# Attention with bare exponentials: the rows out of the value product are scaled by transposed inverse sums

## The chip, the cores and the metric

The kernel runs on one core of one Trainium2 chip. The metric is the time on the device of one launch, in microseconds (us); the smaller the better. TensorE (PE) multiplies matrices, VectorE (DVE), ScalarE (ACT) and GpSimd (POOL) work elementwise, SyncE (SP) issues most transfers.

## The reference

One encoder layer is applied to a prompt of 256 tokens and a sample of 1024 tokens, with model width 1024. Its attention has 8 heads of width 64 and merges three dilated windows; this equals one softmax over all keys with a bias that holds the logarithm of how many windows contain a key, and -1e30 where none does:

```
s = (q @ k.T) / 8 + rel_bias + log(count)          # float32
p = exp(s - max(s)); den = sum(p)
attn = (p / den) @ v
x = LN(alpha * x + concat(attn, gmlp) @ W_out)
x = LN(alpha * x + ExpertChoiceMoE(x))             # 16 SwiGLU experts, d_ff 2816
```

Matmuls whose results decide the routing are done in parts: a high part rounded to the fast 32-bit matmul type (fp32r) and a low part, the rest.

## The kernel before, in words

The stages follow one another: input projection (to about 315 us of the span), attention (to about 520 us), output projection with the first layer norm and the router (to about 692 us), and the experts (to the end). The change touches the attention alone.

Attention is a loop over 32 rounds, written out by hand on each engine; four rounds make a head, and a round treats two tiles of 128 queries of the sample against all 1024 keys. The prompt's two query tiles are one "short" tile for each head, scored in the second of its four rounds (`short_scored_in`, L324). Below, r0 to r3 are the rounds of a head. Engines read their queues in order and meet only by semaphores. In round R:

- PE: `scores(R)` (L666): four matmuls for the high parts (L676), the short scores in r1 (L687, L688), four pairs of matmuls for the low parts (L694). Then `values(R-2)` (32 matmuls, L717), in r0 `short_values` (L728), in r3 the transposes of the short tile, and in every round those of the two tiles of round R-1 (`turn_probs`, L698, 8 transposes for a tile, L702).
- VectorE: `add_bias` (L1331) takes scores out of PSUM, adds the bias and finds the row's maximum (L1328). `normalise_probs` (L1351) takes the reciprocal of the row's sum (L1358) and multiplies the exponentials by it in place (L1361). `attended` (L1364) copies the value product into `attT` (L1368). The order is: bias of tile 0, normalise tile 1 of round R-1, bias of tile 1, in r2 normalise the short tile, in r1 the short bias, then `attended` of round R-2, then normalise tile 0 of round R.
- ScalarE: exponential of tile 0 with its row sum (`exponent`, L1035), copies of the transposed tiles out of PSUM (`probs_copy`, L1027), exponential of tile 1, in r1 the short exponentials (L1043), and `split_high` (L1017): the fp32r high parts of the next head's k and q (64x1024 in r0 and r1, two of 64x256 in r2).
- GpSimd subtracts each high part from its k or q (L1692), and SP then moves the parts to where the next head's matmuls read them (L488).

PSUM has 8 banks of 512 columns. Six of them form three pairs, which the score tiles and the transposed tiles use in turn (`pair_uses`, L335); each use waits for the one three before it: scores must have been taken by VectorE, transposed tiles by ScalarE (`pair_free`, L652). Bank 6 is for value products, bank 7 for short scores. There are two buffers for scored tiles and four for exponentials.

At the end of the stage VectorE and ScalarE split W_out into parts (`wout_low`, `wout_high`), and the first matmuls of the output projection wait for them one by one (L759).

Of the kernel before, what the change touches and what calls it, by code (L numbers as in the profile page):

```python
# [15 lines left out]
P = 128  # L16
# [78 lines left out]
def build(nc, a, outs):  # L95
# [10 lines left out]
    with ExitStack() as ctx:  # L106
# [47 lines left out]
        q_again = [place(f"q_again{i}", at, L_SAMPLE // 2, dt=F32R) for i, at in enumerate((3840, 29952))]  # L154
        wout = place("wout_raw", 43008, KT, D)
# [84 lines left out]
        s_soft = sem("probs_normalised")  # L240
# [82 lines left out]

        def short_scored_in(R):  # L324
            return 0 <= R < ROUNDS and R % PAIRS == SHORT_ROUND

        def scores_done(R):

            h, r = divmod(R, PAIRS)
            return (PAIRS + 1) * h + r + 1 + (r >= SHORT_ROUND)  # L330

        def short_scores_done(h):
            return (PAIRS + 1) * h + SHORT_ROUND + 1
# [226 lines left out]
        def _(pe):  # L560
# [91 lines left out]
            def pair_free(use):  # L652

                if use in used_before:
                    what, n = used_before[use]
                    pe.wait_ge(s_scored if what == "scores" else s_ptc, n + 1)
                return bank_pair[use]
# [8 lines left out]
            def scores(R):  # L666

                h, r = divmod(R, PAIRS)
                if r == 0:
                    parts_ready(h, 1)  # L670
                first = [0, 0]
                for i in range(2):
                    first[i] = pair_free(("scores", tile_no(R, i)))
                    q0 = (2 * r + i) * P
                    for c in range(2):
                        nc.tensor.matmul(psum[:, first[i] + c, :], q_parts[h % 2][:, q0:q0 + P],  # L676
                                         k_high[h % 2][:, c * 512:c * 512 + 512], start=True, stop=False)
                if r == SHORT_ROUND:
                    parts_ready(h, 0)
                    if h < 2:  # L680
                        pe.wait_ge(s_zero, h + 1)
                    if h:
                        pe.wait_ge(s_scored, short_no(h - 1) + 1)
                    for j in range(PT):
                        q0 = parts_col(j * P)
                        out, q = psum[:, 7, j * L_PROMPT:(j + 1) * L_PROMPT], q_parts[h % 2][:, q0:q0 + P]
                        nc.tensor.matmul(out, q, k_high[h % 2][:, OF_PIECE[0]], start=True, stop=False)  # L687
                        last = nc.tensor.matmul(out, q, k_low[h % 2][:, OF_PIECE[0]], start=False, stop=True)  # L688
                    last.then_inc(s_qk, 1)
# [6 lines left out]
                last.then_inc(s_qk, 1)  # L696

            def turn_probs(n, blocks):  # L698
                pe.wait_ge(s_soft, n + 1)
                b = pair_free(("turned", n))  # L700
                for k in range(blocks):
                    last = nc.tensor.transpose(psum[:, b + k // 4, k % 4 * P:(k % 4 + 1) * P], probs[n % 4][:, k * P:(k + 1) * P], ident)  # L702
                last.then_inc(s_pt, 1)

            def values(R):

                h = R // PAIRS
                tiles = tile_no(R, 0), tile_no(R, 1)
                pe.wait_ge(s_ptc, tiles[1] + 1)
                bank = value_bank(R)  # L710
                if bank == 6:
                    pe.wait_ge(s_att, taken_out[group_of[tiles[0]]])
                else:
                    pe.wait_ge(s_scored, short_no(HEADS - 1) + 1)
                for k in range(KT):
                    for i in range(2):
                        last = nc.tensor.matmul(psum[HD * i:HD * i + HD, bank, 0:P], v_rows[:, S_TILE + k, h * HD:(h + 1) * HD],  # L717
                                                probsT[tiles[i] % 4][:, k, :], start=k == 0, stop=k == KT - 1)
                last.then_inc(s_pv, 1)

            def short_values(h):
                n = short_no(h)
                pe.wait_ge(s_ptc, n + 1)
                if h == HEADS - 1:
                    pe.wait_ge(s_att, taken_out[group_of[n]])
                for k in range(PT):
                    for j in range(PT):
                        last = nc.tensor.matmul(psum[HD * j:HD * j + HD, 6, P:2 * P], v_rows[:, k, h * HD:(h + 1) * HD],  # L728
                                                probsT[n % 4][:, PT * j + k, :], start=k == 0, stop=k == PT - 1)
                last.then_inc(s_pv, 1)  # L730

            for R in range(ROUNDS):
                scores(R)
# [213 lines left out]
        def _(act):  # L947
# [69 lines left out]
            def split_high(h, step):  # L1017

                what, piece = HIGH_STEPS[step]
                c0, cn = PIECES[piece]  # L1020
                here = halves(h)[0]
                if h >= 2 and step == 0:
                    act.wait_ge(s_qk, (PAIRS + 1) * (h - 1))
                src = (q_tile(h // 2) if what == "q" else kT[:, h // 2, :])[here, c0:c0 + cn]
                nc.scalar.copy((q_parts if what == "q" else k_high)[h % 2][here, OF_PIECE[piece]], src).then_inc(s_kq, 1)

# [8 lines left out]
            def exponent(n):  # L1035
                act.wait_ge(s_scored, n + 1)
                if n >= 4:
                    act.wait_ge(s_pt, n - 3)
                col = n % 4 * 2
                nc.scalar.activation(probs[n % 4][:, :], scored[:, n % 2, :], ACT.Exp, bias=nmx[:, col:col + 1],  # L1040
                                     scale=-1.0, accum_out=den[:, col:col + 1]).then_inc(s_probs, 1)

            def short_exponents(h):  # L1043
                n = short_no(h)
                act.wait_ge(s_scored, n + 1)
                if n >= 4:
                    act.wait_ge(s_pt, n - 3)
                for j in range(PT):
                    col, cols = n % 4 * 2 + j, slice(j * L_PROMPT, (j + 1) * L_PROMPT)
                    ins = nc.scalar.activation(probs[n % 4][:, cols], scored[:, n % 2, cols], ACT.Exp, bias=nmx[:, col:col + 1],  # L1050
                                               scale=-1.0, accum_out=den[:, col:col + 1])
                ins.then_inc(s_probs, 1)

# [40 lines left out]

            act.wait_ge(s_wout, 32)
# [132 lines left out]
        def _(dve):  # L1228
# [122 lines left out]
            def normalise_probs(n, parts):  # L1351

                width = (L_SAMPLE, L_PROMPT)[parts - 1]
                dve.wait_ge(s_probs, n + 1)
                if n >= 2:
                    dve.wait_ge(s_soft, n - 1)
                r = rden[:, n % 2 * 2:n % 2 * 2 + parts]
                link(nc.vector.reciprocal(r, den[:, n % 4 * 2:n % 4 * 2 + parts]))  # L1358
                for j in range(parts):
                    pr = probs[n % 4][:, j * width:(j + 1) * width]  # L1360
                    ins = nc.vector.tensor_scalar(pr, pr, r[:, j:j + 1], None, ALU.mult)  # L1361
                ins.then_inc(s_soft, 1)

            def attended(h, first_tile, group, bank, c0):  # L1364
                dve.wait_ge(s_pv, group + 1)
                for i in range(2):
                    t0 = (first_tile + i) * P
                    nc.vector.tensor_copy(attT[HD * (h % 2):HD * (h % 2) + HD, h // 2, t0:t0 + P],  # L1368
                                          psum[HD * i:HD * i + HD, bank, c0:c0 + P]).then_inc(s_att, 1)
# [11 lines left out]
            def long_attended(R):  # L1381
                attended(R // PAIRS, S_TILE + 2 * (R % PAIRS), group_of[tile_no(R, 0)], value_bank(R), 0)

            def short_attended(h):
                attended(h, 0, group_of[short_no(h)], 6, P)
# [26 lines left out]
            normalise_probs(tile_no(ROUNDS - 1, 1), 1)  # L1412
# [375 lines left out]
```

## Time and profile before

| | us |
|---|---|
| median of 3 runs (lowest, highest) | 2731.94 (2727.18, 2734.06) |
| the profiled execution's own time | 2726.64 |
| its span, first to last instruction | 2724.8 |
| busy: PE, weight loads, DVE, ACT, POOL | 2635.3, 2060.4, 1841.1, 1556.5, 228.5 |
| attention stage, about | 315 to 520 |

The profile is of one execution. Busy time is a sum over instructions; matmuls overlap their neighbours, so PE at 97% isn't PE without waits. The mean granted clock of TensorE is 0.989 of its full 2.4 GHz, and 1.00 in every stretch of the attention stage.

### The profile page before, as it was taken

The numbers are of one execution on the slowest core, as the hardware profiler recorded it, in microseconds if no ns is written. First come the engines' busy times: TensorE is split into PE (matmuls) and PEld (weight loads), VectorE is DVE, ScalarE is ACT, GpSimd is POOL, SyncE is SP. The second block draws the span as 40 slices with busy tenths as digits, with TensorE's granted clock in tenths as the row PEclk, the third lists the DMA queues.
The fourth block names the chain that finished last, engine by engine and source line by source line (L and its number), as shares of the span: only waits on it lengthen the run. The fifth ranks groups of instructions, "written<-read, shape, count | busy, mean of one in ns | idle before, by whom it ended". The sixth has DMA issues, their size and how long they took to land.

```text
span 2724.8 us, 49556 instructions
## 1 busy us (share of the span) xinstructions
PE 2635.3 (97%) x20658; PEld 2060.4 (76%) x20658; DVE 1841.1 (68%) x2227; ACT 1556.5 (57%) x1989; POOL 228.5 (8%) x217
## 2 busy tenths in 40 slices
PE   8999999996799999999999999999999999999997
PEld 8898777774677777777777777777777777777765
DVE  4331388757777677767766776777677667767788
ACT  3102488621566666666666666666666666666663
POOL 0100132000000000000000000000001000000044
PEclk9999999998899999999999999999999999999998
DMA  5100233334679788878768797888787687878895
GB/s 187 32 32 25 72 86 110 102 117 154 227 278 314 272 285 298 307 269 321 273 258 300 284 315 267 285 294 304 273 321 280 257 296 282 310 272 285 299 338 210
DMA packets 299003, 646.50 MB, mean 237 GB/s; under 512 B 22899, under 2 KB 72499, under 8 KB 298739
## 3 DMA queue, kind: packets, MB, share of 16 engines
q1 hardware_dynamic: 288124, 610.95, 62.1%
q0 software_dynamic: 9024, 26.87, 3.6%
q10 hardware_dynamic: 1632, 5.51, 0.5%
q8 instruction: 164, 2.69, 0.4%
q14 instruction: 59, 0.48, 0.0%
HBM read 607.34 MB, written 26.28 MB: 233 GB/s over the span
## 4 chain that ended last, share of the span: by engine, by line
PE 90%; DVE 6%; issue 2%; ACT 1%; DMA 0%; POOL 0%; DVEq 0%; SPq 0%; ACTq 0%; POOLq 0%
PE banks L903 17%; PE banks L580 14%; PE banks L860 12%; PE banks L861 12%; PE banks L862 12%; PE banks L879 11%; PE banks L916 5%; DVE w_parts L1253 2%; PE banks L702 1%; PE banks L891 1%; PE banks L717 1%; DVE scored L1328 1%; ACT probs L1040 1%; PE banks L676 0%; PE banks L830 0%
## 5 line engine op out<-in xcount | busy, mean ns | idle before, releaser
L1253 DVE TENSOR_TENSOR w_parts<-raw_units,w_parts 128x1024 fp32r<-128x1024 f32 x1056 | 1273.0, 1226 | 445.4 <-ACT w_parts L1197 410.5
L1197 ACT CAST w_parts<-raw_units 128x1024 fp32r<-128x1024 f32 x1056 | 1101.9, 1052 | 543.7 <-PE banks L862 262.0
L860 PE MATMUL banks<-w_parts,xs_parts 128*128 128x512 f32 x1408 | 562.6, 400 | 4.7 <-DVE w_parts L1253 4.0
L861 PE MATMUL banks<-w_parts,xs_parts 128*128 128x512 f32 x1408 | 549.9, 391 | 0.0
L862 PE MATMUL banks<-w_parts,xs_parts 128*128 128x512 f32 x1408 | 549.6, 390 | 0.0
L903 PE MATMUL banks<-w_parts,h_parts 128*128 128x512 f32 x2112 | 498.3, 393 | 0.8 <-DVE w_parts L1253 0.8
L903 PEld LDWEIGHTS banks<-w_parts,h_parts 128*128 128x128 f32 x2112 | 391.4, 188 | 90.9 <-issue 10.0
L860 PEld LDWEIGHTS banks<-w_parts,xs_parts 128*128 128x128 f32 x1408 | 264.7, 188 | 82.9 <-issue 25.5
L879 PE MATMUL banks<-raw_units,xs_short 128*32 128x256 f32 (+1 forms) x6144 | 317.5, 362 | 0.0
L862 PEld LDWEIGHTS banks<-w_parts,xs_parts 128*128 128x128 f32 x1408 | 264.8, 188 | 56.9
L861 PEld LDWEIGHTS banks<-w_parts,xs_parts 128*128 128x128 f32 x1408 | 265.2, 188 | 51.2
L879 PEld LDWEIGHTS banks<-raw_units,xs_short 128*32 128x32 f32 x6144 | 188.5, 110 | 124.1 <-issue 22.5
L1722 POOL DMA_INDIRECT acc_rows<-ys,idx x15 | 31.1, 2074 | 1687.1 <-ACT ys_prompt L1179 1687.1
L580 PE MATMUL banks<-x_parts,win_parts 128*128 128x512 f32 (+1 forms) x864 | 165.7, 354 | 0.0
L580 PEld LDWEIGHTS banks<-x_parts,win_parts 128*128 128x128 f32 x864 | 142.8, 189 | 22.7
L916 PE MATMUL banks<-raw_units,h_short 128*32 128x256 f32 x2816 | 158.6, 380 | 0.0
L916 PEld LDWEIGHTS banks<-raw_units,h_short 128*32 128x32 f32 x2816 | 88.3, 110 | 63.4 <-issue 8.5
L1152 ACT ACTIVATE silu_gate_short<-banks 128x128 f32<-128x128 f32 x96 | 22.2, 266 | 191.2 <-PE banks L879 191.2
L580 PE MATMUL banks<-win_parts,x_parts 128*128 128x256 f32 x960 | 117.6, 284 | 0.0
L580 PEld LDWEIGHTS banks<-win_parts,x_parts 128*128 128x128 f32 x960 | 115.7, 192 | 0.2 <-issue 0.2
L1575 DVE TENSOR_TENSOR hidden_short<-silu_gate_short,banks 128x128 f32<-128x128 f32 x96 | 23.5, 272 | 117.3 <-ACT silu_gate_short L1152 117.3
L1328 DVE CUSTOM_DVE_ANT_0 scored<-banks,relT 128x1024 f32<-128x1024 f32 (+1 forms) x80 | 83.4, 1058 | 19.8 <-PE banks L694 16.3
(207 smaller groups left out, 2119.8 us busy)
## 6 DMA issues: line engine op xcount, KB each, us to landing
raw_units<-in_w_gate SPq DMA_DIRECT2D x352, 512.0 KB, 8.8
raw_units<-in_w_up SPq DMA_DIRECT2D x352, 512.0 KB, 9.7
raw_units<-in_w_down SPq DMA_DIRECT2D x352, 512.0 KB, 8.0
win_raw<-in_w_in SPq DMA_DIRECT2D x10, 1024.0 KB, 5.3
relT<-rel_bias SPq DMA_DIRECT2D x8, 960.0 KB, 4.5
x_rows<-x SPq DMA_DIRECT2D x10, 512.0 KB, 2.6
acc_rows<-ax SPq DMA_DIRECT2D x10, 512.0 KB, 2.8
fin<-acc_rows POOLq DMA_DIRECT2D x10, 512.0 KB, 8.0
```

Source lines behind the costliest of these rows:

```text
L580: last = nc.tensor.matmul(out, w_of(wp), x_of(xp), start=first and n == 0, stop=last_one and n == 2)
L702: last = nc.tensor.transpose(psum[:, b + k // 4, k % 4 * P:(k % 4 + 1) * P], probs[n % 4][:, k * P:(k + 1) * P], ident)
L860: nc.tensor.matmul(out, xs_parts[:, HI, k, :], w_hi, start=k == 0, stop=False)
L861: nc.tensor.matmul(out, xs_parts[:, LO, k, :], w_hi, start=False, stop=False)
L862: last = nc.tensor.matmul(out, xs_parts[:, HI, k, :], w_lo, start=False, stop=k == KT - 1)
L879: last = nc.tensor.matmul(psum[32 * g:32 * g + 32, short_bank(e, c), 0:n // 2].rearrange("p (j f) -> p j f", j=2), xs_short[:, k, e % 4 * ...
L903: last = nc.tensor.matmul(psum[:, pair(e, NC)[half], :], h_parts[:, h_part, f, :], w_parts[:, w_part, slot, half * 512:half * 512 + 512], ...
L916: last = nc.tensor.matmul(psum[32 * g:32 * g + 32, short_bank(e, NC), 0:QUARTER], h_short[:, f, :], raw[:, (e * UNITS + GU_UNITS + f) % RI ...
L1197: nc.scalar.copy(w_parts[:, HI, n % SPLIT, :], raw[:, n % RING, :]).then_inc(s_hi, 1)
L1253: return nc.vector.tensor_tensor(out, whole, high.bitcast(F32), ALU.subtract)
L1328: return nc.vector.tensor_tensor_reduce(out=scored[:, n % 2, cols], in0=src, in1=relT[h % 2][:, lo:hi + 1][:, ::-1], scale=1.0, scalar=3e3 ...
L1722: pool.indirect_dma_start(acc_d, rows_at(0, e, P), ys, None, compute_op=ALU.add).then_inc(s_scat, 16)
```

## The change

VectorE no longer multiplies the exponentials. They are transposed as they are, so the value product comes out unscaled. For each round, VectorE takes the reciprocals of both tiles' row sums, each broadcast over 64 columns, into a 128x128 tile; PE transposes it into bank 7; ScalarE copies it to SBUF; and `attended` becomes a multiplication of the value product with it. The short tile gets the same treatment with buffers of its own. The casts of `split_high` move from ScalarE to VectorE, where they stand last in a round. The short scores move behind the long tiles' low parts, and on PE each round begins with the transpose of the inverses of round R-2. Row sums have fixed columns by round parity, so `exponent` waits for the inverses of round R-2.

```diff
             def turn_probs(n, blocks):
-                pe.wait_ge(s_soft, n + 1)
+                pe.wait_ge(s_probs, n + 1)
...
+            def turn_inverse(R):
+                pe.wait_ge(s_inv, R + 1)
+                if R:
+                    pe.wait_ge(s_over, R)
+                if short_scored_in(R - 2):
+                    pe.wait_ge(s_over_p, (R - 2) // PAIRS + 1)
+                if short_scored_in(R + 1):
+                    pe.wait_ge(s_scored, short_no((R + 1) // PAIRS) + 1)
...
+                nc.tensor.transpose(psum[:, inverse_bank(R), 0:P], inv_den, ident).then_inc(s_turned, 1)
...
             def scores(R):
...
                 last.then_inc(s_qk, 1)
+                if r == SHORT_ROUND:
...
+                    if R >= 2:
+                        pe.wait_ge(s_over, R - 1)
...          # the four short matmuls of L687 and L688, from ahead of the low parts
...
             for R in range(ROUNDS):
+                if short_scored_in(R - 3):
+                    turn_short_inverse((R - 3) // PAIRS)
+                if R >= 2:
+                    turn_inverse(R - 2)
                 scores(R)
...
+            turn_short_inverse(HEADS - 1)
+            turn_inverse(ROUNDS - 2)
             short_values(HEADS - 1)
             turn_probs(tile_no(ROUNDS - 1, 0), KT)
             turn_probs(tile_no(ROUNDS - 1, 1), KT)
             values(ROUNDS - 2)
+            turn_inverse(ROUNDS - 1)
             values(ROUNDS - 1)
...
             def exponent(n):
...
+                if round_of(n) >= 2:
+                    act.wait_ge(s_inv, round_of(n) - 1)
...
+            def over_copy(R):
+                act.wait_ge(s_turned, R + 1)
+                if R:
+                    act.wait_ge(s_att, taken_out[group_of[tile_no(R - 1, 0)]] + 2)
+                nc.scalar.copy(over_den, psum[:, inverse_bank(R), 0:P]).then_inc(s_over, 1)
...          # in round R on ScalarE, ahead of everything else
+                if short_scored_in(R - 3):
+                    over_short_copy((R - 3) // PAIRS)
+                if R >= 2:
+                    over_copy(R - 2)
                 if R < ROUNDS:
                     exponent(tile_no(R, 0))
...
-                if R // PAIRS + 1 < HEADS:
-                    for step in HIGH_AT.get(R % PAIRS, ()):
-                        split_high(R // PAIRS + 1, step)
...          # behind the last exponentials, ahead of the splits of W_out
+            over_copy(ROUNDS - 1)
...
+            def invert(R):
+                dve.wait_ge(s_probs, tile_no(R, 1) + 1)
+                nc.vector.reciprocal(inv_den.rearrange("p (i c) -> p i c", c=HD),
+                                     den[:, 2 * (R % 2):2 * (R % 2) + 2].unsqueeze(2).to_broadcast([P, 2, HD])).then_inc(s_inv, 1)
...
+            def attended(h, first_tile, group, bank, c0, scale):
                 dve.wait_ge(s_pv, group + 1)
                 for i in range(2):
...
+                    nc.vector.tensor_tensor(attT[HD * (h % 2):HD * (h % 2) + HD, h // 2, t0:t0 + P], psum[rows, bank, c0:c0 + P],
+                                            scale[rows, :], ALU.mult).then_inc(s_att, 1)
...
             for R in range(ROUNDS):
                 add_bias(R, 0)
-                if R >= 1:
-                    normalise_probs(tile_no(R - 1, 1), 1)
                 add_bias(R, 1)
-                if short_scored_in(R - 1):
-                    normalise_probs(short_no((R - 1) // PAIRS), PT)
...          # short bias, attended of R - 2 as before
-                normalise_probs(tile_no(R, 0), 1)
+                if short_scored_in(R - 1):
+                    invert_short((R - 1) // PAIRS)
+                if R >= 1:
+                    invert(R - 1)
+                if R // PAIRS + 1 < HEADS:
+                    for step in HIGH_AT.get(R % PAIRS, ()):
+                        split_high(R // PAIRS + 1, step)
```

## Rows read from the trace of the kernel before

**Rows 1.** Busy time by stretch, one head: stretch, its length, then PE, PEld, DVE, ACT, POOL, clock.
```profile
418.92:443.95 25.03, 23.96 (x242) 18.98 (x241) 21.92 (x51) 21.36 (x34) 7.54 (x10) 1.00 0.37 96
```

**Rows 2.** The chain in order of time, r0 into r1: start, us, what.
```profile
413.10 0.93 PE banks L676 x4
414.03 0.66 PE banks L694 x4
414.69 1.90 PE banks L717 x32
416.59 0.43 PE banks L728 x8
417.02 1.90 PE banks L702 x16
418.92 0.96 PE banks L676 x4
...
420.36 0.66 PE banks L694 x4
```

**Rows 3.** Timeline of PE: start, us, instruction, idle before it and who ended it.
```profile
412.86 1.17 PE L676 MATMUL banks<-k_high,q_parts 128*128 128x512 f32 x4
...
418.68 1.21 PE L676 MATMUL banks<-k_high,q_parts 128*128 128x512 f32 x4
...
424.77 1.19 PE L676 MATMUL banks<-k_high,q_parts 128*128 128x512 f32 x4
...
430.49 1.56 PE L676 MATMUL banks<-k_high,q_parts 128*128 128x512 f32 x4
...
437.07 1.06 PE L702 MATMUL banks<-ident,probs 128*128 128x128 f32 x8 [0.79 <-DVE nmx L1328]
437.89 1.17 PE L676 MATMUL banks<-k_high,q_parts 128*128 128x512 f32 x4
```

**Rows 4.** Timeline of DVE, r2 into r3, columns as in rows 3.
```profile
430.54 1.64 DVE L1361 TENSOR_SCALAR probs<-probs,rden 128x256 f32<-128x256 f32 x2
...
435.70 1.21 DVE L1328 CUSTOM_DVE_ANT_0 scored<-banks,relT 128x1024 f32<-128x1024 f32 x1
```

**Rows 5.** Groups of DVE instructions by shape: busy us, mean ns of one, idle before.
```profile
L1328 DVE CUSTOM_DVE_ANT_0 scored<-banks,relT 128x1024 f32<-128x1024 f32 x64 | 77.9, 1218 | 19.8 <-PE banks L694 16.3 <-ACT probs L1040 3.1
...
L1361 DVE TENSOR_SCALAR probs<-probs,rden 128x1024 f32<-128x1024 f32 x64 | 51.2, 800 | 2.3
L1368 DVE COPY attT<-banks 64x128 f32<-64x128 f32 x80 | 23.0, 287 | 3.1 <-PE banks L717 1.1
...
L1575 DVE TENSOR_TENSOR hidden_short<-silu_gate_short,banks 128x128 f32<-128x128 f32 x80 | 21.4, 284 | 117.3 <-ACT silu_gate_short L1152 117.3
...
L1358 DVE RECIPROCAL rden<-den 128x1 f32<-128x1 f32 x64 | 10.1, 157 | 0.6 <-ACT probs L1040 0.2
...
L1328 DVE CUSTOM_DVE_ANT_0 scored<-banks,relT 128x256 f32<-128x256 f32 x16 | 6.1, 415 | 0.0
...
L1358 DVE RECIPROCAL rden<-den 128x2 f32<-128x2 f32 x8 | 1.3, 160 | 0.0
```

**Rows 6.** Groups of ACT instructions by shape, columns as in rows 5.
```profile
L1160 ACT COPY h_short<-banks 128x128 f32<-128x128 f32 x80 | 21.8, 273 | 0.0
...
L1025 ACT CAST k_high<-kT 64x1024 fp32r<-64x1024 f32 x7 | 7.3, 1041 | 0.1
```

**Rows 7.** Timeline of ACT at the start of r1, columns as in rows 3.
```profile
418.09 1.93 ACT L1033 COPY probsT<-banks 128x1024 f32<-128x1024 f32 x2 [0.85 <-PE banks L702]
419.90 1.16 ACT L1040 ACTIVATE probs<-scored,nmx 128x1024 f32<-128x1024 f32 x1
...
421.18 1.04 ACT L1025 CAST k_high<-kT 64x1024 fp32r<-64x1024 f32 x1
```

**Rows 8.** The chain in order of time at the stage's end, columns as in rows 2.
```profile
516.08 3.67 PE banks L717 x64
520.41 1.67 DVE wout_parts_back L1253 x2
```

More of the change, by code:

```diff
@@ L154, in build @@
         q_again = [place(f"q_again{i}", at, L_SAMPLE // 2, dt=F32R) for i, at in enumerate((3840, 29952))]
+        inv_den, inv_short, over_den, over_short = (place(name, at, P) for name, at in (("inv_den", 30464), ("inv_den_short", 30592),
+                                                                                       ("over_den", 20352), ("over_den_short", 32640)))
         wout = place("wout_raw", 43008, KT, D)
@@ L239, in build @@
         s_qk, s_scored, s_probs = sem("qk_done"), sem("scored"), sem("probs_ready")
-        s_soft = sem("probs_normalised")
+        s_inv, s_inv_p = sem("den_inverted"), sem("den_inverted_short")
+        s_turned, s_turned_p = sem("inverse_turned"), sem("inverse_turned_short")
+        s_over, s_over_p = sem("inverse_copied"), sem("inverse_copied_short")
         s_pt, s_ptc, s_pv, s_att = sem("probsT_done"), sem("probsT_copied"), sem("pv_done"), sem("att_out")
@@ L322, in short_no, with copied, inverse_bank, round_of @@
             return PER_HEAD * h + 2 * SHORT_ROUND + 2
+        SECOND = {tile_no(R, 1): R for R in range(ROUNDS)}
+        def copied(eng, n):
+            eng.wait_ge(s_ptc, n + 1)
+        def inverse_bank(R):
+            return bank_pair["turned", tile_no(R, 0)] if R == ROUNDS - 1 else 7
+        def round_of(n):
+            return SECOND[n] if n in SECOND else SECOND[n + 1]
+        def den_cols(n):
+            if n in SECOND or n + 1 in SECOND:
+                return 2 * (SECOND.get(n, SECOND.get(n + 1)) % 2) + (n in SECOND)
+            return 4
         def short_scored_in(R):
@@ L329, in scores_done @@
             h, r = divmod(R, PAIRS)
-            return (PAIRS + 1) * h + r + 1 + (r >= SHORT_ROUND)
+            return (PAIRS + 1) * h + r + 1 + (r > SHORT_ROUND)
         def short_scores_done(h):
-            return (PAIRS + 1) * h + SHORT_ROUND + 1
+            return (PAIRS + 1) * h + SHORT_ROUND + 2
         pair_uses = []
@@ L655, in pair_free @@
                     what, n = used_before[use]
-                    pe.wait_ge(s_scored if what == "scores" else s_ptc, n + 1)
+                    if what == "scores":
+                        pe.wait_ge(s_scored, n + 1)
+                    else:
+                        copied(pe, n)
                 return bank_pair[use]
@@ L677, in scores @@
                                          k_high[h % 2][:, c * 512:c * 512 + 512], start=True, stop=False)
[L678 to L689, printed above, removed]
                 for c in range(2):
@@ L696, in scores @@
                 last.then_inc(s_qk, 1)
+                if r == SHORT_ROUND:
+                    parts_ready(h, 0)
+                    if h < 2:
+                        pe.wait_ge(s_zero, h + 1)
+                    if h:
+                        pe.wait_ge(s_scored, short_no(h - 1) + 1)
+                    if R >= 2:
+                        pe.wait_ge(s_over, R - 1)
+                    for j in range(PT):
+                        q0 = parts_col(j * P)
+                        out, q = psum[:, 7, j * L_PROMPT:(j + 1) * L_PROMPT], q_parts[h % 2][:, q0:q0 + P]
+                        nc.tensor.matmul(out, q, k_high[h % 2][:, OF_PIECE[0]], start=True, stop=False)
+                        last = nc.tensor.matmul(out, q, k_low[h % 2][:, OF_PIECE[0]], start=False, stop=True)
+                    last.then_inc(s_qk, 1)
             def turn_probs(n, blocks):
-                pe.wait_ge(s_soft, n + 1)
+                pe.wait_ge(s_probs, n + 1)
                 b = pair_free(("turned", n))
@@ L703, in turn_probs, with turn_short_inverse @@
                 last.then_inc(s_pt, 1)
+            def turn_inverse(R):
[6 more added lines that the diff above has]
+                    pe.wait_ge(s_scored, short_no((R + 1) // PAIRS) + 1)
+                if R == ROUNDS - 1:
+                    copied(pe, tile_no(R, 0))
+                nc.tensor.transpose(psum[:, inverse_bank(R), 0:P], inv_den, ident).then_inc(s_turned, 1)
+            def turn_short_inverse(h):
+                pe.wait_ge(s_inv_p, h + 1)
+                pe.wait_ge(s_over, PAIRS * h + SHORT_ROUND + 1)
+                nc.tensor.transpose(psum[:, 7, P:2 * P], inv_short, ident).then_inc(s_turned_p, 1)
             def values(R):
@@ L708, in values @@
                 tiles = tile_no(R, 0), tile_no(R, 1)
-                pe.wait_ge(s_ptc, tiles[1] + 1)
+                copied(pe, tiles[0])
+                copied(pe, tiles[1])
                 bank = value_bank(R)
@@ L722, in short_values @@
                 n = short_no(h)
-                pe.wait_ge(s_ptc, n + 1)
+                copied(pe, n)
                 if h == HEADS - 1:
@@ L1015, in _ @@
                         first_high(1)
[L1017 to L1025, printed above, removed]
             def probs_copy(n, blocks):
@@ L1038, in exponent @@
                     act.wait_ge(s_pt, n - 3)
+                if round_of(n) >= 2:
+                    act.wait_ge(s_inv, round_of(n) - 1)
                 col = n % 4 * 2
                 nc.scalar.activation(probs[n % 4][:, :], scored[:, n % 2, :], ACT.Exp, bias=nmx[:, col:col + 1],
-                                     scale=-1.0, accum_out=den[:, col:col + 1]).then_inc(s_probs, 1)
+                                     scale=-1.0, accum_out=den[:, den_cols(n):den_cols(n) + 1]).then_inc(s_probs, 1)
             def short_exponents(h):
@@ L1047, in short_exponents @@
                     act.wait_ge(s_pt, n - 3)
+                if h:
+                    act.wait_ge(s_inv_p, h)
                 for j in range(PT):
@@ L1050, in short_exponents, with over_short_copy @@
                     ins = nc.scalar.activation(probs[n % 4][:, cols], scored[:, n % 2, cols], ACT.Exp, bias=nmx[:, col:col + 1],
-                                               scale=-1.0, accum_out=den[:, col:col + 1])
+                                               scale=-1.0, accum_out=den[:, den_cols(n) + j:den_cols(n) + j + 1])
                 ins.then_inc(s_probs, 1)
+            def over_copy(R):
[3 more added lines that the diff above has]
+                nc.scalar.copy(over_den, psum[:, inverse_bank(R), 0:P]).then_inc(s_over, 1)
+            def over_short_copy(h):
+                act.wait_ge(s_turned_p, h + 1)
+                act.wait_ge(s_turned, PAIRS * h + SHORT_ROUND + 2)
+                if h:
+                    act.wait_ge(s_att, taken_out[group_of[short_no(h - 1)]] + 2)
+                nc.scalar.copy(over_short, psum[:, 7, P:2 * P]).then_inc(s_over_p, 1)
             def cat_copy(t):
@@ L1349, in add_short_bias @@
                 ins.then_inc(s_scored, 1)
[L1351 to L1362, printed above, removed]
@@ L1364, in attended, with split_high @@
-            def attended(h, first_tile, group, bank, c0):
+            def split_high(h, step):
+                what, piece = HIGH_STEPS[step]
+                c0, cn = PIECES[piece]
+                here = halves(h)[0]
+                if h >= 2 and step == 0:
+                    dve.wait_ge(s_qk, (PAIRS + 1) * (h - 1))
+                src = (q_tile(h // 2) if what == "q" else kT[:, h // 2, :])[here, c0:c0 + cn]
+                nc.vector.tensor_copy((q_parts if what == "q" else k_high)[h % 2][here, OF_PIECE[piece]], src).then_inc(s_kq, 1)
@@ new lines, in invert, with invert_short @@
+            def invert(R):
+                dve.wait_ge(s_probs, tile_no(R, 1) + 1)
+                nc.vector.reciprocal(inv_den.rearrange("p (i c) -> p i c", c=HD),
+                                     den[:, 2 * (R % 2):2 * (R % 2) + 2].unsqueeze(2).to_broadcast([P, 2, HD])).then_inc(s_inv, 1)
+            def invert_short(h):
+                dve.wait_ge(s_probs, short_no(h) + 1)
+                nc.vector.reciprocal(inv_short.rearrange("p (i c) -> p i c", c=HD),
+                                     den[:, 4:6].unsqueeze(2).to_broadcast([P, 2, HD])).then_inc(s_inv_p, 1)
@@ L1365, in attended @@
+            def attended(h, first_tile, group, bank, c0, scale):
                 dve.wait_ge(s_pv, group + 1)
                 for i in range(2):
-                    t0 = (first_tile + i) * P
-                    nc.vector.tensor_copy(attT[HD * (h % 2):HD * (h % 2) + HD, h // 2, t0:t0 + P],
-                                          psum[HD * i:HD * i + HD, bank, c0:c0 + P]).then_inc(s_att, 1)
+                    t0, rows = (first_tile + i) * P, slice(HD * i, HD * i + HD)
+                    nc.vector.tensor_tensor(attT[HD * (h % 2):HD * (h % 2) + HD, h // 2, t0:t0 + P], psum[rows, bank, c0:c0 + P],
+                                            scale[rows, :], ALU.mult).then_inc(s_att, 1)
@@ L1381, in long_attended @@
             def long_attended(R):
-                attended(R // PAIRS, S_TILE + 2 * (R % PAIRS), group_of[tile_no(R, 0)], value_bank(R), 0)
+                dve.wait_ge(s_over, R + 1)
+                attended(R // PAIRS, S_TILE + 2 * (R % PAIRS), group_of[tile_no(R, 0)], value_bank(R), 0, over_den)
             def short_attended(h):
-                attended(h, 0, group_of[short_no(h)], 6, P)
+                dve.wait_ge(s_over_p, h + 1)
+                attended(h, 0, group_of[short_no(h)], 6, P, over_short)
             first_low(1)
@@ L1408, in _ @@
                     short_attended((R - 3) // PAIRS)
-                normalise_probs(tile_no(R, 0), 1)
+                if short_scored_in(R - 1):
[5 more added lines that the diff above has]
+                        split_high(R // PAIRS + 1, step)
                 if R == ROUNDS - 2:
                     wout_low(4)
-            normalise_probs(tile_no(ROUNDS - 1, 1), 1)
+            dve.wait_ge(s_turned, ROUNDS - 1)
+            invert(ROUNDS - 1)
             short_attended(HEADS - 1)
```

## The prediction

> **What bounds the kernel now.** First the busy time by stretch, since a mean over 2724.8 us says nothing of a 205 us stage. In one head of the attention stage (25.03 us, one of six heads in a row, all between 25.02 and 25.16) PE is busy 23.96 us, DVE 21.92, ACT 21.36 [rows 1]. So PE is short of its stretch by little more than 1 us, and no other engine has much to give. To see what PE would need without any wait I take the pieces of the chain where they lie end to end [rows 2]: high parts 0.93 to 0.96, low parts 0.66, values 1.90, short values 0.43, the 16 transposes 1.90; in r1 the short scores are the gap from 418.92 + 0.96 to 420.36, 0.48, and in r3 the four short transposes are a quarter of 1.90, also 0.48. That makes r0 5.82, r1 5.90, r2 5.41, r3 5.89: 23.0 us.
>
> The timeline of PE shows how long the rounds are, from one L676 to the next [rows 3]: r0 418.68 - 412.86 = 5.82, r1 6.09, r2 5.72, r3 437.89 - 430.49 = 7.40. So a head loses 2.0 us in waits, and 1.5 of them in r3. There the last 8 transposes start at 437.07, after a wait for `nmx`: they need the bank pair that holds the scores of tile 1, and these are taken by the bias that VectorE starts at 435.70 [rows 4]. VectorE is late since it has four multiplications of exponentials and their reciprocals between the biases, one pair of which takes 1.64 us for two blocks of 256 columns [rows 4]. That is what the change can win: 2.0 us a head, 16 us in all, if it cost nothing.
>
> **Part by part.** *Normalisation gone.* VectorE loses 64 multiplications of 0.80 and the reciprocals of 0.16 [rows 5], and as many short ones, some 7 us of queue in a head. What it is worth is read from PE's waits alone.
>
> *Inverses.* VectorE gains 5 reciprocals of 128x128 a head. No row shows one that wide. From below: 0.157 for one column and 0.160 for two [rows 5]. From above: 1.22, the pass over 1024 columns in the same rows. A plain pass costs (1.218 - 0.415) / 768 = 1.05 ns a column [rows 5]; the second column of a reciprocal cost 3 ns by the means, which is nearer to 1 than to 8 columns' worth. I take 0.16 + 127 x 1.05 ns = 0.29.
>
> The Trainium skill (VectorE: DVE Perf Modes, "First, the fixed hardware budget") says that a reciprocal is an iterative divide with a repeat count of 8. The rows of one and two columns don't show eight steps for the second column; were the rule to hold for each column, it is the second rival below.
>
> *Multiplication in `attended`.* 0.284 for a 128x128 product with one side in PSUM against 0.287 for the copy [rows 5]: nothing. *Casts on VectorE.* Between 0.35 (half the column of a multiplication) and 1.22 each for 1024 columns; I take 0.75, a little under the multiplication of the same columns, 0.80 [rows 5]. They stand last in the round, and the table below shows more than 1 us between their end and VectorE's next work, so neither end costs anything. ScalarE loses 2 x 1.04 and two small casts [rows 6]. What follows a cast (GpSimd's subtraction, SP's moves) comes earlier than before, and the next head needs it a round or more later. *Inverse copies on ScalarE.* 0.27 each, as the 128x128 copy out of PSUM [rows 6].
>
> *Transposes of inverses on PE.* 5 a head, each 1.90 / 16 = 0.12 [rows 2], 0.6 a head. From above 0.28, if PE drains around each.
>
> The new waits decide. I lay one head out from the start of r1 (418.92 in rows 2), with a bias 1.15 until the next instruction and 1.27 until ScalarE can start, an exponential 1.25 until its sum can be read, a transposed tile's copy 0.96 (1.93 for two) [rows 4, 5, 7].
> - r1. ScalarE starts the second exponential of the round before at 0.98 and is free at 2.26 (419.90 and 421.18) [rows 7]; only then comes the inverse copy: 2.53. PE: inverse transpose 0.12, high 1.08, low 1.74. Bank 7 is still to be read by that copy, so the short scores wait until 2.58: 0.84 us, with values and both transposed tiles queued behind them. Then 3.06, values 4.96, transposes 6.86. r1 is 6.86 against 6.09. VectorE: biases 1.78 to 4.2, short biases to 5.0, attended to 5.6, inverse 5.9 (needed at 6.86), cast 6.65.
> - r2. ScalarE copies from 5.95 to 7.85, exponential to 9.1, short ones to 10.1. PE runs through: 6.86 + 0.12 + 0.95 + 0.66 + 3.80 = 12.4, r2 5.53 against 5.72. VectorE's biases wait for free score buffers, 9.1 and 10.15, and end at 11.5; attended 12.1, short inverse 12.4, inverse 12.7.
> - r3. PE wants that inverse at 12.4 and waits 0.35 with its transposed scores behind it. Then high, low 14.5, values 16.4, short transposes 16.85. VectorE's second bias is done at 16.9, and is wanted at 17.8: the old wait is gone. End 18.75: r3 is 6.36 against 7.40.
> - r0. Two inverse transposes, 5.82 + 0.24 = 6.06. Inverses: low ends at 1.84, two biases 4.2, four multiplications 5.4, inverse 5.7, in time.
>
> Sum of a head: +0.24 + 0.77 - 0.19 - 1.04 = -0.22 us. Eight heads: -1.8; the first head's r1 has no such copy to wait for, so -2.5. At the end of the stage the chain goes from the value products to VectorE's low parts of W_out [rows 8]. ScalarE now can't start the high parts before its last inverse copy, which waits for `attended` of round 30: from the end of the last value product, -1.90 + 0.6 + 0.27 + 1.04 = about 0.0, while `attended` of round 31 still takes 0.6. Hidden, by that 0.6. Everything behind it is unchanged code.
>
> So 2726.64 - 2.5 = 2724.1 us for an execution like the profiled one. That one lay 5.3 us under the median of the three runs, 2731.94; as a median I expect 2729.4.
>
> **The rivals.** *The waits I added don't bind* (faster): without the wait in r1 (0.84, seven times) and in r3 (0.35, eight times) it is 8.7 us less, -11.2, a median of 2720.7. For it: in r3 and r0 ScalarE does idle ahead of tiles, so it could run earlier than in my table. Against: in r1 the order of ScalarE's queue puts the copy behind an exponential that itself is behind two copies that wait for PE's transposes [rows 7]; nothing in the change moves that.
>
> *A wide reciprocal is slow* (slower): if each of its columns holds VectorE for eight plain ones, it takes 0.16 + 127 x 8 x 1.05 ns = 1.22. In r1 it is ready at 6.8, just in time. In r2 two stand one behind the other: 12.1 + 2.44 = 14.5 against 12.4, 1.8 us more than in the forecast, at the head of PE's queue. In r0 5.4 + 1.22 = 6.6 against 6.06, 0.6 more. 2.4 a head, 19 us: +17, a median of 2749. It is slower by 0.3% from about 0.9 us for one reciprocal on. For it: an operation that isn't a plain pass. Against: the step from one to two columns [rows 5].
>
> *The handoff starts each round* (slower): PE now begins every round with an instruction that depends on VectorE, one transpose that others can't be sent ahead of. If the chain exponential, reciprocal, transpose costs 0.3 to 0.4 a round above my table, 32 rounds make +11, so +8 to +9, a median of 2740. For it: VectorE's inverse comes 0.3 to 1 us ahead of PE in r0 and r1 only, little for queues that drift. Against: PE's waits before show few such losses outside r3.
>
> **How the numbers follow.** A measurement of this kernel can't tell less than 0.3% (8.2 us) from no change. The forecast, -2.5, with its own range 2724 to 2736 (PE's transposes at 0.28 would add 6), has 0.55. Rival one 0.18, some of it under the bound; rival two 0.14; rival three 0.13, about half of it inside the bound. With small shares beyond that gives faster 0.20, same 0.56, slower 0.24. The range 2717 to 2742 takes in rival one and three and leaves out rival two.
>
> **What would show it.** Reciprocals of 0.3 us, in 128x128. In r3 no wait of L702 for `nmx`. In r1 PE waits about 0.8 before the short scores, for ScalarE's inverse copy; if this is absent, rival one. In r3 PE's first instruction waits 0.35 for the reciprocal; over 1.5 there is rival two. A head takes 24.8 us; DVE's busy time in it falls from 21.9 to about 17. Wrong would be a head over 25.5 or under 24, or a change of more than 2 us behind 530 us of the span.

## The result: slower by 0.43%, and the profile after

| | before | after |
|---|---|---|
| median of 6 runs each, us | 2728.28 | 2740.06 |
| lowest to highest | 2726.64 to 2734.06 | 2739.32 to 2745.48 |
| ratio, 95% interval | | 1.0043, 1.0032 to 1.0055 |
| profiled execution: time, span | 2726.64, 2724.8 | 2739.32, 2737.5 |

Executions of one kernel lie up to 8 us apart, so a small difference of medians is read below together with the length of a head in the traces.

Of the 12.7 us between the two spans, 11.4 lie in the attention stage. The first matmuls of the output projection that run without a wait begin at 527.51 in the chain before and at 538.90 after; 1.3 us are left for the 2200 us behind it. By the starts of the short values in r0, the first lies at 341.08 before and 341.38 after, and that of six heads later at 491.63 and 500.26. So the six heads between them lose 8.3 us, 1.39 each (25.09 before, 26.48 after, on average), and the end of the stage the other 2.8.

One head after, from the start of r0 to the next, in the busy time by stretch (columns as in [rows 1]):

```profile
443.72:470.19 26.47, 24.33 (x248) 19.50 (x247) 19.08 (x39) 19.54 (x35) 7.06 (x10) 1.00 0.33 91
```

The head takes 26.47 us where it took 25.03 [rows 1]. PE is busy 24.33 us of it and now waits 2.1 us. VectorE is less busy than before (19.1 us, and 21.9 before), but 17 was foreseen. The timeline of PE in that head (columns as in [rows 3]; in the changed kernel L701 is the high parts, L743 the transpose of the inverses, L721 the short scores; `inv_den` is VectorE's tile of inverses and `over_den` ScalarE's copy of its transpose) answers to [rows 3]:

```profile
443.72 1.17 PE L701 MATMUL banks<-k_high,q_parts 128*128 128x512 f32 x4
...
450.23 0.33 PE L743 MATMUL banks<-ident,inv_den 128*128 128x128 f32 x1 [0.43 <-DVE inv_den L1427]
450.31 1.17 PE L701 MATMUL banks<-k_high,q_parts 128*128 128x512 f32 x4
...
452.32 0.36 PE L721 MATMUL banks<-k_high,q_parts 128*128 128x256 f32 x1 [0.18 <-ACT over_den L1106]
...
457.18 0.33 PE L743 MATMUL banks<-ident,inv_den 128*128 128x128 f32 x1 [0.35 <-DVE inv_den L1427]
457.26 1.17 PE L701 MATMUL banks<-k_high,q_parts 128*128 128x512 f32 x4
...
464.07 0.33 PE L743 MATMUL banks<-ident,inv_den 128*128 128x128 f32 x1 [1.18 <-DVE inv_den L1427]
464.15 1.17 PE L701 MATMUL banks<-k_high,q_parts 128*128 128x512 f32 x4
...
470.19 1.17 PE L701 MATMUL banks<-k_high,q_parts 128*128 128x512 f32 x4
```

The wait for `nmx` in r3 is gone, and r3 is 6.04 instead of 7.40. But r0, r1 and r2 are 6.59, 6.95 and 6.89 instead of 5.82, 6.09 and 5.72, and at the end of each PE waits for `inv_den` (0.43, 0.35 and 1.18 us). What is late there is to be seen in VectorE's timeline of r2:

```profile
461.60 0.61 DVE L1439 TENSOR_TENSOR attT<-banks,over_den 64x128 f32<-64x128 f32 x2
462.24 0.95 DVE L1432 RECIPROCAL inv_den_short<-den 128x128 f32<-128x128 f32 x1
463.11 0.90 DVE L1427 RECIPROCAL inv_den<-den 128x128 f32<-128x128 f32 x1
```

The groups of the attention stage (columns as in [rows 5]) give the price of each new instruction:

```profile
L1427 DVE RECIPROCAL inv_den<-den 128x128 f32<-128x128 f32 x32 | 30.0, 938 | 1.1 <-PE banks L743 0.4
...
L1439 DVE TENSOR_TENSOR attT<-banks,over_den 64x128 f32<-64x128 f32 x64 | 18.4, 288 | 3.1 <-PE banks L763 1.7
...
L743 PE MATMUL banks<-ident,inv_den 128*128 128x128 f32 x32 | 10.0, 314 | 16.0 <-DVE inv_den L1427 16.0
...
L1106 ACT COPY over_den<-banks 128x128 f32<-128x128 f32 x32 | 8.5, 267 | 1.8 <-DVE attT L1439 1.8
...
L1422 DVE CAST k_high<-kT 64x1024 fp32r<-64x1024 f32 x7 | 4.6, 662 | 0.1
```

The multiplication costs as much as the copy did (0.288 against 0.287), the copy out of PSUM 0.267 (0.27 foreseen), the cast 0.66 (0.75). A reciprocal costs 0.94, not 0.29, and PE idles 16.0 us for it in all.

At the end of the stage there is a wait that the whole heads don't have. In r1 of the last head ScalarE's copy of the inverse stands behind a cast of W_out, and the short scores wait for it:

```profile
504.88 1.04 ACT L1123 CAST wout_parts_front<-wout_raw 128x1024 fp32r<-128x1024 f32 x1
...
506.23 0.36 PE L721 MATMUL banks<-k_high,q_parts 128*128 128x256 f32 x1 [1.12 <-ACT over_den L1106]
```

### The profile page after: what moved, and what is told of

The parts are those of the page before. It is cut to its first block, busy times and chain, and to the rows that moved or that the text cites. A ratio compares the mean times of both kernels' runs of the same rounds, so it can differ in the third digit from the quotient of the medians.

```text
span 2737.5 us, 49609 instructions
## 1 busy us (share of the span) xinstructions
PE 2641.2 (96%) x20698; PEld 2066.5 (75%) x20698; DVE 1820.2 (66%) x2143; ACT 1546.0 (56%) x2001; POOL 226.7 (8%) x217
## 4 chain that ended last, share of the span: by engine, by line
PE 90%; DVE 6%; issue 2%; DMA 1%; ACT 0%; POOL 0%; SPq 0%; ACTq 0%; DVEq 0%; POOLq 0%
PE banks L956 17%; PE banks L602 14%; PE banks L913 12%; PE banks L914 12%; PE banks L915 12%; PE banks L932 11%; PE banks L969 5%; DVE w_parts L1316 1%; PE banks L944 1%; PE banks L701 1%; DVE scored L1391 1%; PE banks L729 1%; PE banks L763 1%; DVE inv_den L1427 1%; PE banks L707 1%
```

## The experiments

Theory A: the wide reciprocal sticks out at the head of PE's queue, and ScalarE's inverse copy holds the short scores; with both gone the change is faster than before. Rival B: the handoff from VectorE to PE costs by itself, however short the reciprocal. All times are medians. The ratios compare with runs of the kernel before on the same chip, and their 95% intervals stand in brackets.

**The price by width.** The kernel before, with this on VectorE at its start, where it has nothing to do (one execution):

```diff
+            trial = place("trial", 46592, 256)
+            link(nc.vector.memset(trial, 3.0))
+            for width in (1, 2, 4, 8, 16, 32, 64, 128):
+                for _ in range(2):
+                    link(nc.vector.reciprocal(trial[:, 0:width], trial[:, 128:128 + width]))
+            for width in (32, 64, 128):
+                link(nc.vector.tensor_copy(trial[:, 0:width].rearrange("p (i c) -> p i c", i=2),
+                                           trial[:, 128:130].unsqueeze(2).to_broadcast([P, 2, width // 2])))
```

> The kernel before, with reciprocals of 1, 2, 4, 8, 16, 32, 64 and 128 columns (twice each) on a scratch tile at VectorE's start, where it has nothing to do, and three broadcast copies of 32, 64 and 128 columns. It shows the price by width. Theory A: 6.1 ns for each column beyond the first few, against 1.05 ns for a plain pass, so 0.16 for 1 and 0.94 for 128. Rival: a plain reciprocal costs 1.05 ns a column (0.29 for 128), and it is the broadcast source that made 0.94 of it.

Groups of VectorE in its first 12 us:

```profile
L1242 DVE RECIPROCAL trial<-trial 128x128 f32<-128x128 f32 x2 | 1.9, 953 | 0.1
L1242 DVE RECIPROCAL trial<-trial 128x64 f32<-128x64 f32 x2 | 1.1, 553 | 0.1
L1242 DVE RECIPROCAL trial<-trial 128x32 f32<-128x32 f32 x2 | 0.7, 353 | 0.1
L1242 DVE RECIPROCAL trial<-trial 128x16 f32<-128x16 f32 x2 | 0.5, 253 | 0.1
L1242 DVE RECIPROCAL trial<-trial 128x8 f32<-128x8 f32 x2 | 0.4, 203 | 0.1
L1242 DVE RECIPROCAL trial<-trial 128x4 f32<-128x4 f32 x2 | 0.4, 178 | 0.1
L1242 DVE RECIPROCAL trial<-trial 128x1 f32<-128x1 f32 x2 | 0.3, 166 | 0.1
L1242 DVE RECIPROCAL trial<-trial 128x2 f32<-128x2 f32 x2 | 0.3, 166 | 0.1
...
L1244 DVE COPY trial<-trial 128x128 f32<-128x128 f32 x1 | 0.2, 226 | 0.0
```

From 2 columns on it is a straight line: (953 - 166) / 126 = 6.25 ns a column, six times the 1.05 of a plain pass. The source here wasn't a broadcast, and the 128 columns take 0.953 all the same, so the broadcast isn't the cause. One and two columns cost the same: they lie on a floor, and their difference says nothing of the slope.

**Narrow reciprocal.** The changed kernel with this (and the same for the short tile):

```diff
-                nc.vector.reciprocal(inv_den.rearrange("p (i c) -> p i c", c=HD),
-                                     den[:, 2 * (R % 2):2 * (R % 2) + 2].unsqueeze(2).to_broadcast([P, 2, HD])).then_inc(s_inv, 1)
+                link(nc.vector.reciprocal(rden[:, 0:2], den[:, 2 * (R % 2):2 * (R % 2) + 2]))
+                nc.vector.tensor_copy(inv_den.rearrange("p (i c) -> p i c", c=HD),
+                                      rden[:, 0:2].unsqueeze(2).to_broadcast([P, 2, HD])).then_inc(s_inv, 1)
```

> The changed kernel, but each wide reciprocal (128x128 from a broadcast source) becomes one of 128x2 and a copy that broadcasts it over 64 columns. Theory A (the wide reciprocal, 0.94 us in the changed kernel, holds PE at the start of rounds r1, r2 and r3): an inverse is ready after about 0.4 us, the waits of PE's L743 go in r1 and r2 and shrink to about 0.6 in r3, a head falls from 26.5 to about 25.0 us and the kernel lands within 3 us of the kernel before. Rival B (the handoff is what costs: every round begins with a transpose that depends on VectorE): a head stays over 26 us and the time within 3 us of the changed kernel, 12 above the one before.

Measured 2733.86 (single executions 2729.29 to 2734.86), 1.0013 (1.0004 to 1.0022) of the kernel before: by the median 6 us of the 12 are gone, not all. Timeline of PE:

```profile
438.48 1.17 PE L701 MATMUL banks<-k_high,q_parts 128*128 128x512 f32 x4
...
444.53 1.17 PE L701 MATMUL banks<-k_high,q_parts 128*128 128x512 f32 x4
...
447.06 0.36 PE L721 MATMUL banks<-k_high,q_parts 128*128 128x256 f32 x1 [0.70 <-ACT over_den L1106]
...
451.44 1.21 PE L701 MATMUL banks<-k_high,q_parts 128*128 128x512 f32 x4
...
457.81 0.33 PE L743 MATMUL banks<-ident,inv_den 128*128 128x128 f32 x1 [0.71 <-DVE inv_den L1428]
457.89 1.18 PE L701 MATMUL banks<-k_high,q_parts 128*128 128x512 f32 x4
...
463.94 1.17 PE L701 MATMUL banks<-k_high,q_parts 128*128 128x512 f32 x4
```

r0 is 6.05 and r1 6.91 (the table of the prediction has 6.06 and 6.86, with its wait for ScalarE's copy). r2 and r3 are together 12.50 against 11.89: VectorE's first bias of r2 begins 9.41 after the start of r1 (table: 9.1), and two narrow inverses take 0.8 with their copies, not 0.6, so the inverse is 0.5 later than foreseen. A head is 25.46 here and 25.41 on average over six, 1.07 less than in the changed kernel.

**Inverse ahead of the multiplications**, first with the wide reciprocal, then with the narrow one. On VectorE:

```diff
+                if short_scored_in(R - 1):
+                    invert_short((R - 1) // PAIRS)
+                if R >= 1:
+                    if R >= 2:
+                        dve.wait_ge(s_turned, R - 1)
+                    invert(R - 1)
...
                 if R >= 2:
                     long_attended(R - 2)
                 if short_scored_in(R - 3):
                     short_attended((R - 3) // PAIRS)
-                if short_scored_in(R - 1):
-                    invert_short((R - 1) // PAIRS)
-                if R >= 1:
-                    invert(R - 1)
```

> The changed kernel with its wide reciprocals, but VectorE does them ahead of the multiplications of the value product instead of behind them. Theory A: r0 and r1 lose their waits for the inverse, r3 still waits about 1.0 us behind two wide reciprocals, a head of about 25.5 us, the kernel 4 us above the one before. Rival B (the handoff costs, wherever the reciprocal stands): a head over 26 us, 12 us above the one before.

> The narrow reciprocal with its broadcast copy, done ahead of the multiplications of the value product. Theory A: the last wait for an inverse, 0.7 us at the start of r3, goes; the wait of the short scores in r1 stays; a head 24.8 us, about 2729. Rival C: 2732 to 2735, as e1_narrow, since nothing but the order on VectorE changes.

Measured: wide 2733.82, 1.0019 (1.0010 to 1.0028), head 25.7 to 25.9; narrow 2727.37, 0.9999 (0.9990 to 1.0008), head 24.71. Both are near what theory A has. In the wide kernel the waits for `inv_den` are left at the start of r3 alone, six of 1.0 us on average between 340 and 510 us. In the narrow one none of PE's matmuls is listed as waiting for it between 340 and 500 us, though every round still begins with the transpose. So B falls.

**More reciprocal.** The changed kernel with one of 64 columns ahead of each wide one:

```diff
+                link(nc.vector.reciprocal(inv_den[:, 0:HD], den[:, 2 * (R % 2):2 * (R % 2) + 1].to_broadcast([P, HD])))
```

> The changed kernel with one more reciprocal of half the width (64 columns, the same values) ahead of each wide one. Theory A, cost by the column: the added ones take about 0.55 us each; PE waits 0.55 longer in r0, r1 and r2 and 1.1 longer in r3, a head of about 29.2 us, 20 us or more above the changed kernel. If the cost were per instruction, the added ones would take 0.94 and a head 31. Rival B (PE is held by the handoff and not by the reciprocal's length): under 5 us above the changed kernel.

Measured 2769.75, 29.7 over the changed kernel. The added ones take 0.54 (groups of the attention stage), so the price is by the column:

```profile
L1429 DVE RECIPROCAL inv_den<-den 128x128 f32<-128x128 f32 x28 | 26.7, 953 | 1.0
L1427 DVE RECIPROCAL inv_den<-den 128x64 f32<-128x64 f32 x28 | 15.1, 538 | 0.6
```

Not all of the 29.7 are waits. Six heads of this trace take 29.3 to 30.6 us, 30.1 on average; two of them (columns as in [rows 1], the clock is the third number from the end):

```profile
345.39:375.90 30.51, 26.04 (x250) 20.81 (x248) 21.86 (x45) 19.69 (x35) 7.06 (x10) 0.94 0.31 79
435.80:465.10 29.30, 24.53 (x249) 19.50 (x247) 22.25 (x45) 19.65 (x35) 7.06 (x10) 1.00 0.34 90
```

At full clock a head is 2.8 us longer than in the changed kernel, which is the waits, 23 us in eight heads. In the four longer ones PE is also busy 1.5 us more, and the granted clock, 1.00 otherwise, was 0.66 in five of their microseconds. The same happens twice outside the six. So an estimated 7 us of the 29.7 are the clock's, six times 1.2 from these two rows.

**Short scores behind the value products**, so that ScalarE's copy out of bank 7 is done in time. With the narrow reciprocal, with that and the early inverse, with the early inverse alone, and by itself:

```diff
                 last.then_inc(s_qk, 1)
+
+            def short_scores(R):
+                h, r = divmod(R, PAIRS)
                 if r == SHORT_ROUND:
                     parts_ready(h, 0)
...
                 if R >= 2:
                     values(R - 2)
+                short_scores(R)
```

> The narrow reciprocal with its broadcast copy (as in e1_narrow), and in r1 the short scores stand behind the value products instead of ahead of them, so that PE no longer waits for ScalarE's copy of the inverse out of bank 7. Theory A (two waits made the change slow: the reciprocal and this copy): r1 falls from 6.9 to about 6.1 us, a head from 25.5 to 24.7, some 6 us less than e1_narrow, about 2728. Rival C (what is left over the kernel before in e1_narrow is PE's added transposes and the handoff, not this wait; the late short scores make VectorE late instead): 2732 to 2735.

> Narrow reciprocal, ahead of the multiplications, and short scores behind the value products. Theory A: neither wait is left, r0 to r3 are 6.05, 6.0, 5.55 and 6.05, a head 23.7 us against 25.1 before; about 2719, 9 to 12 us under the kernel before. Rival C: not under the kernel before.

> As e8_all (inverse ahead of the multiplications, short scores behind the value products), but with the changed kernel's wide reciprocals. Theory A: what a wide reciprocal costs is only what sticks out past PE's own work. With the better order it is hidden in r0 and r1, and two in a row stick out by about 0.9 us at the start of r3: a head 24.6 us against 23.7, 6 to 8 us over e8_all. Rival E (the 0.5 us that a narrow one saves count each time, 5 a head): 18 us or more over e8_all.

> The changed kernel with only its short scores moved behind the value products in r1; wide reciprocals, behind the multiplications. Theory A: in the changed kernel itself this wait is nearly covered (0.18 us before the short scores), since PE starts r1 late for the reciprocal anyway; so under 3 us less than the changed kernel, where the same move took 10 us off e1_narrow. Rival F (the moves' gains add up whatever else waits): 8 to 10 us less.

With the kernels above they fill a grid (median, then the mean length of six whole heads in the trace, us; the kernel before is at 2726.9 to 2728.5 beside all of them, with heads of 25.09):

| | wide reciprocal | narrow |
|---|---|---|
| as changed | 2740.06, 26.48 | 2733.86, 25.41 |
| inverse early | 2733.82, 25.74 | 2727.37, 24.71 |
| short scores late | 2738.15, 26.46 | 2723.78, 24.55 |
| both | 2726.61, 24.73 | 2717.22, 23.68 |

The gains don't add: by themselves the late short scores bring 0.02 us a head in the changed kernel and 0.86 with the narrow reciprocal (1.9 and 10.1 us by the medians), since with the wide one PE comes to r1 late anyway (0.18 us of wait in the timeline of the changed kernel). The narrow reciprocal brings 1.07, 1.03, 1.91 or 1.05 us a head (6.2, 6.5, 14.4 or 9.4 by the medians), for the same 0.55 us of VectorE on each of its five inverses. The last one was foreseen as 6 to 8; eight heads of 1.05 are 8.4. Rival E, 18 or more, falls, and so does F. What sticks out is again `inv_den` at the start of r3, here 0.86 (PE of the kernel with the wide reciprocal and both moves):

```profile
435.28 0.33 PE L746 MATMUL banks<-ident,inv_den 128*128 128x128 f32 x1 [0.86 <-DVE inv_den L1431]
```

With all three, the version to keep: 0.9955 of the kernel before (0.9941 to 0.9968), 9.8 us faster. Its busy time in one head, from r2 to the next r2, and its PE timeline:

```profile
419.23:442.91 23.68, 23.68 (x249) 19.50 (x247) 16.23 (x45) 19.43 (x35) 7.04 (x10) 1.00 0.38 101
```

```profile
419.23 1.18 PE L701 MATMUL banks<-k_high,q_parts 128*128 128x512 f32 x4
...
424.93 1.18 PE L701 MATMUL banks<-k_high,q_parts 128*128 128x512 f32 x4
...
430.98 1.17 PE L701 MATMUL banks<-k_high,q_parts 128*128 128x512 f32 x4
...
436.90 1.17 PE L701 MATMUL banks<-k_high,q_parts 128*128 128x512 f32 x4
...
442.91 1.18 PE L701 MATMUL banks<-k_high,q_parts 128*128 128x512 f32 x4
```

PE is busy all 23.68 us: the 23.0 without any wait and the five transposes at 0.12. This also settles B, since no wait is left in a kernel that has the handoff in every round.

**The casts alone.** The kernel before with `split_high` taken from ScalarE and put behind `normalise_probs` on VectorE:

```diff
                 normalise_probs(tile_no(R, 0), 1)
+                if R // PAIRS + 1 < HEADS:
+                    for step in HIGH_AT.get(R % PAIRS, ()):
+                        split_high(R // PAIRS + 1, step)
```

> The kernel before with only the casts of the next head's k and q moved from ScalarE to the end of VectorE's rounds; it still normalises the exponentials. Theory A: VectorE is the late engine in r2 and r3 there, so the casts of r1 and r2 (0.69 and twice 0.28) add to r3's wait, 0.5 us or more a head, 4 us or more slower than before. Rival D: ScalarE's relief is worth as much, no change.

Measured 2728.44, 0.9997 (0.9988 to 1.0006): no change. Theory A was wrong here, although VectorE was late in r3; six heads of the trace are 24.9 on average, not longer than before. D's "no change" came out, but whether ScalarE's relief is the reason wasn't followed up.

## Why the prediction was wrong

The direction was wrong: -2.5 us foreseen, +11.8 by the medians. The step that failed is "*Inverses*": 0.16 + 127 x 1.05 ns = 0.29 for a reciprocal that takes 0.94. I read the slope from the step of one to two columns [rows 5], both of which lie on the floor of 0.166; the widths show 6.25 ns a column. Both ends of my range, 0.16 and 1.22, held it; the choice between them rested on a difference that carried no information. The Trainium skill (VectorE: DVE Perf Modes, "First, the fixed hardware budget") has the reciprocal as an iterative divide with a repeat count of 8 and gives no time for it. Read as eight plain columns of 1.05 ns for each, that is an estimate of 8.4 ns; it points the right way, but the run shows 6.25, and the measurement decides.

The mechanism of the second rival is what happened, at a smaller size: a slowdown of 0.3% was to begin at about 0.9 us, "two stand one behind the other" in r2, and PE's first instruction of r3 waited 1.18 (0.35 in the forecast, over 1.5 for the rival). With 0.94 put in, the table gives r2 an inverse at 12.1 + 1.88 = 14.0 against 12.4, and the whole head about 26.3; 26.47 was measured. That it comes so near is in part luck: the table's waits would then be 0.28, 0.84 and 1.6, 2.7 us together, where 2.1 were measured, and PE's work 23.6 where it was busy 24.3.

- Normalisation gone, r3's wait for `nmx` gone: right, r3 is 1.4 us shorter. The "some 7 us of queue" that VectorE loses in a head are too few: by [rows 5] it is 8 x (0.80 + 0.16) + 2 x 0.79 + 0.16 = 9.4. That entered neither the sum nor the range.
- Multiplication, cast, copies, and a single transpose that PE needs not wait for: right. Each came out within 0.1 us of its price.
- The wait of the short scores in r1, 0.84: hidden in the changed kernel behind the new wait (0.18), and there to be seen as soon as that is gone (0.70 of PE's idle time in the narrow kernel, 0.86 us a head for the move). Its absence was named as the sign of rival one, that the added waits don't bind; here it wasn't, since another added wait did.
- With the reciprocal cheap, the sum still wasn't -2.5: the narrow kernel is at 1.0013, by that ratio some 3.6 us over the kernel before. Of the 6.1 us between them, 8 x 0.61 = 4.9 are r2 and r3, where the inverse is 0.5 later than in the table; the rest wasn't taken apart.
- The end of the stage: ScalarE's last inverse copy does stand in the way of W_out's high parts, as foreseen without a cost; VectorE's low parts follow `attended` at once. From the end of the last value product to the output projection's matmuls it is 7.8 us in both traces. The wait of 1.12 in the last r1, behind the cast of W_out, was not foreseen.

## What to carry to other kernels

A chain handed from engine to engine costs what sticks out at the head of the queue of the engine that bounds, not what its instructions take: the same 0.55 us of VectorE on each inverse were worth 1.0 to 1.9 us a head here, by what else was late. So put the step that the bounding engine waits for ahead of steps that nobody waits for; alone, that brought 0.7 us a head here, and making it shorter 1.1 (6.2 us each by the medians). And don't take a price per column from instructions of one or two columns; where an operation is not a plain pass, do it on the narrow operand and broadcast the result.

## What the runs showed of the hardware

- A float32 reciprocal on VectorE: 0.166 us for 1 and 2 columns, then 6.25 ns a column, 0.953 for 128. A copy that broadcasts two columns over 128 takes 0.226, so both together are 0.4 us for what took 0.94.
- A cast of 64x1024 from float32 to fp32r took 0.66 us on VectorE (0.69 in the narrow kernel) and 1.04 on ScalarE; of 64x256, 0.26 to 0.29 against 0.40.
- At the start of the stage PE waits 2.09 us for the first scores, in the kernel before and after alike. In the profile of before the granted clock stayed at 1.00 behind it; in that of the changed kernel it was 0.66 between 320 and 325 us, a mean of the 2.4 GHz level (1.00) and the 1.2 GHz level, with 16 transposes in 3.01 us instead of 1.97. Over the kernels both cases occur. With more reciprocal it is the same in the heads: behind a wait of 2.29 us that ends at 364.46 the clock is 0.66 between 365 and 370 us, with 32 value matmuls in 3.18 us instead of 1.97, and behind one of 2.29 that ends at 425.54 it stays at 1.00. What decides it was not looked into.
- A clock that falls in another stage can move the time of the whole kernel as much as the variants do. The profiled execution with the wide reciprocal and both moves took 2731.90 us, where the median is 2726.61. It has 0.66 between 50 and 60 us, with PE busy throughout, where the changed kernel has 1.00, and its attention stage begins at 318.59 instead of 314.28. So the trace's heads are the better measure of a change inside the stage.
